# A third result buffer, an earlier state cast and four re-cut transfers and tiles in a hybrid decoder block

### Which function is being tuned?

```python
xn = rms_norm(x, norm_w)                        # x (4, 2048, 2048)
q, k, v, z_attn, z_ssd, xbc, dt_raw, gate_logits = split(xn @ w_in)
attn = dilated_mixture_attention(rope(q), rope(k), v)      # 3 groups x 8 heads of 128
y_attn = (attn * silu(z_attn)) @ w_attn_br
xs, bm, cm = split(silu(causal_depthwise_conv(xbc)))       # 64 heads of 64, 8 groups, state 128
# chunked scan, 8 chunks of 128 tokens a core and group
y_diag = einsum("bcgls,bcgjls,bcsgjp->bclgjp", cb, decay_in, xdt)
state  = state * chunk_decay + chunk_states
y_off  = einsum("bclgn,bcgjpn,bcgjl->bclgjp", cm, prev, exp(cs))
ssd = rms_norm((y_diag + y_off + xs * d_skip) * silu(z_ssd), ssd_norm_w)
merged = gates[0] * y_attn + gates[1] * (ssd @ w_ssd_br)
out = rms_norm(x + merged @ w_out, final_norm_w)
```

### What does the change do?

- The buffers t2 become three; the third takes half the place of wendT, which is split in two halves.
- In `pre`, ScalarE casts the state ahead of the eight exponentials of the next item; in `item`, TensorE does the diagonal product D ahead of the state product O, and VectorE t2 ahead of t1.
- The first gate tile (`za` 0) is computed block by block (`zb`), each 128 tokens after their transposition, in place of two times four blocks; its weights are requested at the very start.
- The attention output is loaded by two transfers at item 58 (before: 6 of 8 slices at item 58, 2 at item 63); buffers of the output weights move for it.
- The last output tile is multiplied, added, squared, scaled and stored in two halves of the columns.

```diff
...
         self.S = carve(43040, [128, 8, 512], F32)
-        self.wendT = carve(59424, [128, 8, 128], F32)
+        self.wendT = [carve(59424 + i * 2048, [128, 8, 64], F32) for i in range(2)]
         self.q1T = carve(63520, [128, 8, 64], F32)
...
         self.t1 = carve(97056, [128, 4, 128], F32)
-        self.t2 = [carve(99104 + i * 2048, [128, 4, 128], F32) for i in range(2)]
+        self.t2 = [carve(o, [128, 4, 128], F32) for o in (99104, 101152, 59424)]
         self.gst = carve(103200, [128, NO], BF16)
...
         self.Wo_a = carve(32768, [128, 2, D], BF16)
-        self.Wo_b = carve(59424, [128, 5, D], BF16)
+        self.Wo_b = [carve(o, [128, D], BF16) for o in (57376, 61472, 65568, 71712, 75808)]
         self.g0s = [self.mT[:, 14 + i, :] for i in range(2)]
-        self.AT = carve(43040, [128, 8, NO], BF16)
-        self.Wo_m = carve(43040, [128, 4, D], BF16)
+        self.AT = carve(43040, [128, 7, NO], BF16)
+        self.AT7 = carve(69664, [128, NO], BF16)
+        self.Wo_m = carve(40960, [128, 4, D], BF16)
         self.rs_bc = carve(81920, [128, NO], F32)
...
     for i in range(1, 4):
-        seq += [("xs", i), ("xq", i + 1), ("xt", i)]
-    seq += [("slot", ("za", 0, 0)), ("xs", 4), ("xq", 5), ("xt", 4), ("xs", 5), ("xq", 6), ("xt", 5), ("ze", ("za", 0, 0)),
-            ("xs", 6), ("xq", 7), ("xt", 6), ("xs", 7), ("xt", 7), ("tables",)]
+        seq += [("xs", i), ("xq", i + 1), ("xt", i), ("zb", i - 1)]
+    seq += [("xs", 4), ("xq", 5), ("xt", 4), ("zb", 3), ("xs", 5), ("xq", 6), ("xt", 5), ("zb", 4), ("ze", ("za", 0, 0)),
+            ("xs", 6), ("xq", 7), ("xt", 6), ("zb", 5), ("xs", 7), ("xt", 7), ("zb", 6), ("zb", 7), ("tables",)]
     za = [("za", n, h) for n in range(4) for h in range(2)]
...
     for n in range(1, 8):
-        seq += [("slot", za[n])] + work[n] + [("ze", za[n])]
+        seq += ([("slot", za[n])] if n > 1 else []) + work[n] + [("ze", za[n])]
     k = step_slots(0)
...
                 SP.wait_ge(*ev.at("ATd", 3))
-                SP.dma_start(out=m.AT[:, 0:6, :], in_=m.ATd[0:768, :].rearrange("(k p) t -> p k t", p=128)).then_inc(*ev.sig("at_front_landed", "AT", 0, by=16))
-            if q == 63:
-                SP.wait_ge(*ev.at("S_bf", 63))
-                SP.dma_start(out=m.AT[:, 6:8, :], in_=m.ATd[768:1024, :].rearrange("(k p) t -> p k t", p=128)).then_inc(*ev.sig("at_back_landed", "AT", 1, by=16))
+                SP.dma_start(out=m.AT, in_=m.ATd[0:896, :].rearrange("(k p) t -> p k t", p=128)).then_inc(*ev.sig("at_front_landed", "AT", 0, by=16))
+                SP.dma_start(out=m.AT7, in_=m.ATd[896:1024, :]).then_inc(*ev.sig("at_back_landed", "AT", 1, by=16))
         elif e[0] == "slot" and e[1][0] == "gate":
...
     SP.dma_start(out=m.fnw_b, in_=m.fnw_d[:, :].rearrange("p (a b) -> p a b", a=4)).then_inc(*ev.sig("fnw_landed", "fnw", by=16))
-    for tb in range(8):
+    for tb in range(7):
         SP.wait_ge(*ev.at("o scaled", tb))
...
             xres_load(tb + 2)
+    for hf in range(2):
+        SP.wait_ge(*ev.at("o scaled last", hf))
+        SP.dma_start(out=m.out[896:1024, hf * 1024:(hf + 1) * 1024].rearrange("t (a b) -> t a b", a=2), in_=m.obuf[1][:, 2 * hf:2 * hf + 2, :],
+                     ).then_inc(*ev.sig("out_stored1", "out", 7 + hf, by=16))
     SP.wait_ge(*ev.at("out", 6))
-    SP.wait_ge(*ev.at("out", 7))
+    SP.wait_ge(*ev.at("out", 8))
...
     def attn(kc, tt):
-        return m.AT[:, kc, tt * 512:(tt + 1) * 512]
+        return (m.AT[:, kc, :] if kc < 7 else m.AT7)[:, tt * 512:(tt + 1) * 512]
...
             x_transpose(e[1])
+        elif e[0] == "zb":
+            i = e[1]
+            wb = tile(("za", 0))
+            PE.wait_ge(*ev.at("xnT", i))
+            oap = bank(2 * (i // 4) + (i % 4) // 2)[:, (i % 2) * 256:(i % 2) * 256 + 256]
+            for kc in range(KC):
+                ins = PE.matmul(out=oap, lhsT=m.xnT[:, kc, NO + i * 128:NO + (i + 1) * 128], rhs=wb[:, kc, 0:256], start=(kc == 0), stop=(kc == KC - 1))
+            if i % 4 == 3:
+                ins.then_inc(*ev.sig("projected", "proj", ("za", 0, i // 4)))
+                free[2 * (i // 4)] = free[2 * (i // 4) + 1] = ("za", 0, i // 4)
         elif e[0] == "dt":
...
             if s[0] == "za":
-                if s[1] == 0:
-                    PE.wait_ge(*ev.at("xnT", 3 if s[2] == 0 else 7))
-                    PE.wait_ge(*ev.at("xnT", 2 if s[2] == 0 else 6))
                 token_major(s, [(NO + (4 * s[2] + i) * 128, 1) for i in range(4)], wb)
...
                 free[7] = ("S", q)
-            PE.wait_ge(*ev.at("S_bf", q))
-            wait_bank(6)
-            for pr in range(4):
-                ins = PE.matmul(out=bank(6)[:, pr * 128:(pr + 1) * 128], lhsT=m.S_bf[q % 2][:, pr * 128:(pr + 1) * 128], rhs=m.CT[b][:, cs],
-                                start=True, stop=True)
-            ins.then_inc(*ev.sig("y_state", "O", q))
-            free[6] = ("t1", q)
             PE.wait_ge(*ev.at("MT", q))
...
             free[5] = ("t2", q)
+            PE.wait_ge(*ev.at("S_bf", q))
+            wait_bank(6)
+            for pr in range(4):
+                ins = PE.matmul(out=bank(6)[:, pr * 128:(pr + 1) * 128], lhsT=m.S_bf[q % 2][:, pr * 128:(pr + 1) * 128], rhs=m.CT[b][:, cs],
+                                start=True, stop=True)
+            ins.then_inc(*ev.sig("y_state", "O", q))
+            free[6] = ("t1", q)
...
         wait_bank(*range(b0, b0 + 4))
+        if tb == 7:
+            for hf in range(2):
+                for kc in range(KC):
+                    for n in (2 * hf, 2 * hf + 1):
+                        ins = PE.matmul(out=bank(b0 + n), lhsT=m.mT[:, kc, tb * 128:(tb + 1) * 128], rhs=m.wo(kc, n), start=(kc == 0), stop=(kc == KC - 1))
+                ins.then_inc(*ev.sig("projected", "proj", "o last", hf))
+            continue
         for kc in range(KC):
...
         A.wait_ge(*ev.at("act", ("x", g, 3)))
-        if q >= 2:
-            A.wait_ge(*ev.at("ysq", q - 2))
+        if q == 2:
+            A.wait_ge(*ev.at("tm", HS[-1]))
+        if q >= 3:
+            A.wait_ge(*ev.at("ysq", q - 3))
         for pr in range(4):
-            ins = A.activation(out=m.t2[q % 2][:, pr, :], in_=m.xact[g % 2][:, pr, cs], func=AF.Copy, scale=cst[:, C_DSK + 4 * g + pr:C_DSK + 4 * g + pr + 1])
+            ins = A.activation(out=m.t2[q % 3][:, pr, :], in_=m.xact[g % 2][:, pr, cs], func=AF.Copy, scale=cst[:, C_DSK + 4 * g + pr:C_DSK + 4 * g + pr + 1])
         ins.then_inc(*ev.sig("x_skip", "skip", q))
...
             A.wait_ge(*ev.at("wend mm"))
-            A.activation(out=m.wendT, in_=bank(4, 2).rearrange("p (c j) -> p c j", c=8), func=AF.Copy).then_inc(*ev.sig("wend_stored", "wendT"))
+            for i in range(2):
+                ins = A.activation(out=m.wendT[i], in_=bank(4, 2).rearrange("p (c j) -> p c j", c=8)[:, :, 64 * i:64 * i + 64], func=AF.Copy)
+            ins.then_inc(*ev.sig("wend_stored", "wendT"))
             A.wait_ge(*ev.at("q1 mm"))
...
         elif e[0] == "pre" and e[1] >= -1:
+            if e[1] >= 0:
+                state_cast(e[1])
             q = e[1] + 1
...
                 ins.then_inc(*ev.sig("decay_exp", "E", q))
-            if e[1] >= 0:
-                state_cast(e[1])
         elif e[0] == "item":
...
     A.activation(out=m.rs_bc, in_=m.rs_bc, func=AF.Exp, scale=-0.5).then_inc(*ev.sig("y_rs", "rs_bc"))
-    for tb in range(8):
+    for tb in range(7):
         ss2 = m.stat[:, 80 + tb:81 + tb]
...
         A.activation(out=m.obuf[tb % 2], in_=m.xres[tb % 2], func=AF.Square, accum_out=ss2).then_inc(*ev.sig("o_squared", "o squared", tb))
+    A.wait_ge(*ev.at("out", 5))
+    for hf in range(2):
+        A.wait_ge(*ev.at("res last", hf))
+        A.activation(out=m.obuf[1][:, 2 * hf:2 * hf + 2, :], in_=m.xres[1][:, 2 * hf:2 * hf + 2, :], func=AF.Square, accum_out=m.stat[:, 87 + hf:88 + hf]).then_inc(*ev.sig("o_squared", "o squared last", hf))
...
                 V.tensor_tensor(out=m.S[:, g, :], in0=m.S[:, g, :], in1=bank(7), op=ALU.add).then_inc(*ev.sig("state_added", "S", q))
+            V.wait_ge(*ev.at("D", q))
+            V.wait_ge(*ev.at("skip", q))
+            V.tensor_tensor(out=m.t2[q % 3], in0=m.t2[q % 3], in1=bank(5).rearrange("p (r t) -> p r t", r=4), op=ALU.add).then_inc(*ev.sig("y_skip_added", "t2", q))
             V.wait_ge(*ev.at("O", q))
...
             V.tensor_tensor(out=m.t1, in0=bank(6).rearrange("p (r t) -> p r t", r=4), in1=m.Erow[q % 2], op=ALU.mult).then_inc(*ev.sig("y_state_scaled", "t1", q))
-            V.wait_ge(*ev.at("D", q))
-            V.wait_ge(*ev.at("skip", q))
-            V.tensor_tensor(out=m.t2[q % 2], in0=m.t2[q % 2], in1=bank(5).rearrange("p (r t) -> p r t", r=4), op=ALU.add).then_inc(*ev.sig("y_skip_added", "t2", q))
...
     V.wait_ge(*ev.at("fnw"))
-    for tb in range(8):
+    for tb in range(7):
         xr, ss2 = m.xres[tb % 2], m.stat[:, 80 + tb:81 + tb]
...
```

(32 more changed lines are left out.)

### What does the profiler show before the change?

How to read it: one execution, slowest core, us unless ns; L and a number is a source line. 1 busy time by engine, 2 the same in 40 slices (tenths; PEclk the granted TensorE clock), 3 DMA queues, 4 the chain that set the end, 5 groups by cost and what they waited for, 6 DMA issues and landing times.

```text
span 2670.8 us, 43641 instructions; the slowest of 8 cores (2646.3 to 2670.8 us)
## 1 busy us (share of the span) xinstructions
PE 2447.1 (92%) x14447; PEld 1328.4 (50%) x14668; DVE 1484.7 (56%) x1729; ACT 1229.0 (46%) x2682; POOL 846.2 (32%) x767
## 2 busy tenths in 40 slices
PE   4999999899899999999999988988989877999998
PEld 3765676566566544444444444433444433444443
DVE  3365465665675645866658577675866843111123
ACT  5422333333333364743357677776777766000001
POOL 1100000000000000100017777787767777233310
PEclk7999999999999999999999999999999989999999
DMA  9833434444434565444445747557565677765564
GB/s 218 203 57 67 79 63 94 98 80 94 98 80 90 102 119 102 97 96 79 83 84 118 151 94 148 131 135 134 116 149 119 139 135 169 193 143 113 110 171 136
DMA packets 141690, 312.76 MB, mean 117 GB/s; under 512 B 24352, under 2 KB 83744, under 8 KB 121376
## 3 DMA queue, kind: packets, MB, share of 16 engines
q0 software_dynamic: 25744, 155.46, 34.2%
q1 hardware_dynamic: 115728, 154.50, 20.6%
HBM read 420.27 MB, written 40.57 MB: 173 GB/s over the span
## 4 chain that ended last, share of the span: by engine, by line
PE 59%; DVE 10%; DMA 9%; ACT 9%; issue 8%; POOL 4%; SPq 1%; DVEq 0%; ACTq 0%; POOLq 0%; another core or an unknown queue 0%
PE ps L834 37%; PE ps L865 8%; PE ps L1142 4%; PE ps L1088 4%; DMA arena<-csd 3%; DVE arena L1629 2%; ACT arena L1384 2%; DMA Gd<-arena 2%; DMA arena<-x 2%; PE ps L985 1%; ACT arena L1215 1%; DMA arena<-Og 1%; DVE arena L1584 1%; POOL arena L1839 1%; ACT arena L1205 1%
## 5 line engine op out<-in xcount | busy, mean ns | idle before, releaser
L834 PE MATMUL ps<-xnT,wbf 128*128 128x512 bf16 x6980 | 1598.9, 385 | 18.5 <-issue 5.9
L834 PEld LDWEIGHTS ps<-xnT,wbf 128*128 128x128 bf16 x7168 | 701.0, 99 | 849.9 <-issue 62.3
L865 PE MATMUL ps<-wbf,xnT 128*128 128x256 bf16 x2880 | 326.0, 275 | 10.1 <-DVE xnT L1426 5.3
L1761 POOL DMA_DIRECT2D wbf<-wt x145 | 82.5, 569 | 743.0 <-PE ps L834 456.4
L865 PEld LDWEIGHTS ps<-wbf,xnT 128*128 128x128 bf16 x2880 | 302.9, 119 | 27.7 <-issue 12.1
L1629 DVE SCALAR_TENSOR_TENSOR arena<-arena,half 128x1024 f32<-128x1024 f32 x144 | 244.1, 1695 | 77.1 <-ACT arena L1333 66.1
L1172 ACT ACTIVATE arena<-arena 128x256 bf16<-128x256 f32 (+1 forms) x192 | 89.2, 465 | 277.6 <-DVE arena L1543 270.9
L1827 POOL TENSOR_TENSOR arena<-arena,cst_s 128x1024 f32<-128x1024 f32 x64 | 168.1, 2628 | 52.4 <-DMA arena<-csd 52.3
L1690 DVE TENSOR_TENSOR arena<-arena 128x1024 bf16<-128x1024 f32 x64 | 111.6, 1744 | 98.7 <-ACT arena L1384 98.7
L1629 DVE SCALAR_TENSOR_TENSOR arena<-arena,cst_s 128x1024 f32<-128x1024 f32 x120 | 154.2, 1285 | 19.3 <-ACT arena L1333 10.4
L1384 ACT ACTIVATE arena<-arena 128x128 f32<-128x128 f32 x512 | 155.9, 390 | 17.1 <-POOL arena L1827 17.1
(11 more groups left out here) (172 smaller groups left out, 2809.0 us busy)
## 6 DMA issues: line engine op xcount, KB each, us to landing
wbf<-wt POOLq DMA_DIRECT2D x136, 1024.0 KB, 10.0
arena<-csd SPq DMA_DIRECT2D x64, 512.0 KB, 6.3
arena<-x SPq DMA_DIRECT2D x16, 1024.0 KB, 13.6
arena<-ecd SPq DMA_DIRECT2D x128, 128.0 KB, 5.2
arena<-Og SPq DMA_DIRECT2D x32, 390.0 KB, 4.9
Og<-arena SPq DMA_DIRECT2D x64, 130.0 KB, 3.6
Gd<-arena SPq DMA_DIRECT2D x32, 256.0 KB, 6.4
arena<-Gd SPq DMA_DIRECT2D x32, 256.0 KB, 4.3
```

The source lines that it names most:

```text
L834: ins = PE.matmul(out=bank(b0 + tt), lhsT=wb[:, kc, ct * 128:(ct + 1) * 128], rhs=rhs(koff + kc, tt), start=(first and kc == 0), stop=(las ...
L865: ins = PE.matmul(out=oap, lhsT=m.xnT[:, kc, t0:t0 + d * 127 + 1:d], rhs=wb[:, kc, 0:256], start=(kc == 0), stop=(kc == KC - 1))
```

### How fast was the old version?

| | |
|---|---|
| time, median of 3 | 2677.52 us (2675.63 to 2973.31) |
| profiled execution | 2671.83 us, span of the slowest core 2670.8 us (cores 2646.3 to 2670.8) |
| TensorE busy | 2447.1 us, 92% |
| VectorE / ScalarE / GpSimd busy | 1484.7 / 1229.0 / 846.2 us |
| granted TensorE clock, mean of the cores | 0.967 to 0.973 |

### What was predicted before the run?

No feeding engine was taken as full; the order of the engines' work cost TensorE time. Terms 43 + 2 + 5 + 3 + 2 = 55 us took 2677.5 to 2622 us, range 2594 to 2657 us.

### What happened to the run time?

The kernel now needs 0.54% less time.

The changed kernel takes 2660.94 us (median; lowest 2658.75), the kernel before 2677.52 us in the same comparison. The ratio is 0.9946, with a 95% interval of 0.9931 to 0.9962: 14.5 us of 2677.52 us, about a quarter of the 55 us forecast. The measured 2660.94 us lie just outside the range of 2594 to 2657 us. Executions in which the cores of one die had a lower granted clock and took some per cent longer (2918.48 us here, 2973.31 us before) are left out of all ratios.

What follows compares the result with a forecast made beforehand.

Steps and rivals of the forecast that it cites:

- the waits only move to the mask chain, and 2660 us remains: In the scan: TensorE's waits shift to GpSimd's mask and the exponentials; called more likely than the slower kernel of 2697 us.
- the wait for the cast state: In the scan: TensorE's 86.7 us in 32 waits; casting ahead of the exponentials was to recover half, 43 us.
- a clock that falls less often: TensorE's clock: 2 us gained, added to the 43 us from the cast wait.
- None of them is full: Middle of the scan: TensorE busy 398.33 of 450 us, its feeding engines 314 to 339; order of work costs the time.
- adds nothing by itself: In the scan: third buffer removes ScalarE's 74.9 us wait for GpSimd's sum of squares; TensorE gains only through the cast term.
- The start: 5 us to be gained: First gate tile: two of four blocks move into gaps, about 5 us gained, with loads still close to the limit.
- strongest way to a slower kernel: Early weight load delays first x blocks; early cast holds exponentials, 0.3 us for each of 64 items; nothing recovered, 2697 us.
- The attention output: 3 us to be gained: Wait for the attention output: 7.6 us, of which 3 us was counted as gained.
- the loads behind come no earlier: Loads behind the attention output come no earlier relative to it, so only 3 us of the 7.6 us wait was counted.
- The last tile: 2 us forecast: Kernel's end: half the residual add (2.29 us) and square (1.91 us) leave the path for one small addition: 2 us.

### Why was the prediction wrong?

The direction was right and the size was not: 55 us were forecast, 14.5 us came (ratio 0.9946, interval 0.9931 to 0.9962). The forecast had named what came close to it, that "the waits only move to the mask chain, and 2660 us remains", but gave it no part in the sum.

The main cause of the measured gain is the third result buffer. With two buffers and all else as changed, the ratio to the kernel before was 1.0002 (0.9944 to 1.0059), so the gain was gone (what was left of it in the scan was lost again at the start), and the scan took 846.7 us (mean of the eight cores), against 836.5 us in the changed kernel and 827.8 to 830.6 us in five other profiles with three buffers. On one chip the mean span of the cores lay between 2651 and 2673 us with two buffers, and between 2636 and 2643 us with three buffers and the cast back in its old place. With the cast alone put back the ratio was 0.9935, with the two orders alone put back 0.9943: nothing lost. So the buffer is the only part of the scan's change whose removal cost time, 10 to 19 us of the scan.

- **The step that failed: the wait for the cast state, 86.7 us on the slowest core, of which half was to come back by casting ahead of the exponentials.** The wait did fall, from 73.9 to 25.2 us a core, which is the 43 us of the forecast and more. But inside the scan TensorE's waits of all kinds fell only from 81.5 to 70.8 us, and the scan shrank by 21.3 us (857.8 to 836.5). With the cast put back behind the exponentials the wait for it rose again to 53.6 us and the scan took 830.6 us, no more than before. So the place of the cast was a place to wait, not the reason for it. The forecast looked one wait ahead and discounted by half; it should have asked what TensorE would wait for next. The trace after names it: weights 12.0 us a core (GpSimd requests them behind its mask, in its order), ScalarE's scaled x 9.3, the gate's product on VectorE 6.1, the state sum 5.8, ScalarE's copy of the product of B and C 5.5. VectorE's wait for the exponentials rose from 86.9 to 126.0 us a core.

- **The clock: 2 us forecast for a clock that falls less often, about 10 us came.** The same matmuls of the scan were busy for 774.7 us before and 764.1 us after, at a mean granted clock of 0.956 and 0.969. This is half of the scan's 21.3 us. So of the 43 us of waiting only 10.7 us came, less than the scan's 21.3 us suggest.

- **What holds the scan.** "None of them is full" was said of ScalarE, VectorE and GpSimd at 314 to 339 of 450 us. That was the wrong reading of such shares: these engines work in a fixed order in a ring, each item passes through each of them several times, and such a ring can be the limit while every member is idle a quarter of the time. With GpSimd's mask cut to one head of eight (the decay values left out), the scan fell from 829.1 to 785.4 us, and TensorE's busy time from 1400 to 2200 us on core 3 rose from 743 to 767 of 800 us. Cutting the row loads in front of the mask to an eighth did nothing (829.1 us, against 827.8 and 829.3 us in two runs that left the scan alone). It is the engines' work, not the loads, that closes the ring. Whether the mask counts by its own time or by what it does to VectorE beside it was not separated.

- **The third buffer "adds nothing by itself".** That was wrong too. ScalarE's wait for GpSimd's squares, 76.2 us a core, was read as off the path, because TensorE did not wait for that write. But it was one turn of the ring: ScalarE's skip term came late by it, VectorE waited 81.7 us a core for the skip term, and GpSimd, ahead of its next squares, 153.7 us for what VectorE adds to it. ScalarE's next steps in order, the exponentials and the evictions, stood behind it too. With the third buffer ScalarE did not wait there, VectorE waited 40.3 us for the skip term, and GpSimd 105.0 us for VectorE; with all changed but two buffers kept, the three waits were 71.1, 80.4 and 141.4 us. Part of this was paid back. VectorE became slower: from 1400 to 2200 us it was busy 565.9 us with two buffers and 593.3 us with three (mean of the cores), and on one core its convolution taps ran beside GpSimd's instructions for 196 us with two and 225 us with three. The same 123 taps took 211 us before and 243 us after; with GpSimd's mask cut to an eighth they took 213 us. ScalarE's wait for these taps rose from 36.0 to 83.9 us, and that rise belongs to the early cast: with three buffers and the cast put back it was 36.1 us.

- **The start: 5 us to be gained, 8.1 us lost.** Computing the first gate tile block by block did what was forecast up to 59 us, then the 5 us went into a wait for the stores of the gate tiles: with the blocks and the old, later weight request the start took 213.4 us, with the whole old start 213.1 us. The loss is the early weight request. It makes the second x block land late (on core 3 ScalarE waits 9.62 us for it in place of 2.38), all later x blocks follow ScalarE's own pace of 5.1 us each, and the start ends 8 to 10 us later. The forecast had this in its strongest way to a slower kernel, and gave it no term of the sum. It also took the blocks as bound by the loads; after the second block they were bound by the chain of square, mean, power and scaling.

- **The attention output: 3 us to be gained, 0.5 us came.** The gap before the branches shrank by 9.8 us and the branches grew by 9.3 us. The next loads of that queue, of the scan's results, are asked for only when the last gate product is done, and TensorE reached them sooner: on core 3 it waited 8.09 us for them, where before the change it had waited 11.7 us for the attention output and then for nothing. The forecast said that the loads behind come no earlier, and should have drawn the full consequence.

- **The last tile: 2 us forecast, 3.1 us came.** The add and the square were each cut in half on the path, 1.22 and 1.06 us in place of 2.29 and 1.91; the store that ends the kernel is smaller as well.

What stays open: with two buffers the changed scan was still 11 us shorter than the scan before (846.7 and 857.8 us), yet neither the early cast nor the orders cost anything when put back with three buffers. The two may do the same work for each other; putting both back at once was not tried, and profiles of different chips are compared here, which differed by up to 9 us in scans that were the same code. Nor was it tested why the clock rose.

### What carries over to other kernels?

A wait that ends last does not measure what its removal brings: here 48.7 us of it went, and the waits of the scan fell by 10.7 us in all. Where several engines hand each item round in a fixed order, list the next wait of the same engine before counting half of the first. Count TensorE's own matmuls too: where its waits fell, their time fell with them (774.7 to 764.1 us), at a higher granted clock. A wait of an engine that seems off the path is not free when that engine's later steps in order feed the path: here removing it was worth more than moving the step that TensorE waited for. And a request moved to the very front competes with the first loads, which are the only ones with nothing to hide behind.

### What did the runs show of the hardware?

VectorE's time for one instruction depends on what GpSimd does meanwhile, and on where its operands lie. On core 3 of the changed kernel, from 1400 to 2200 us (minimum, median, maximum in ns):

```profile
L1738 DVE TENSOR_TENSOR arena<-ps,arena x58: 677/685/686, 1406.6 to 2192.2; 128x512 f32<-128x512 f32 x58
L1727 DVE TENSOR_TENSOR arena<-arena x52: 677/941/2853, 1404.6 to 2198.2; 128x512 f32<-128x512 f32 x52
L1654 DVE SCALAR_TENSOR_TENSOR arena<-arena,half x123: 1274/1985/3266, 1414.9 to 2142.8; 128x1024 f32<-128x1024 f32 x123
```

The product with one operand in PSUM takes 677 to 686 ns every time; the one of the same size with both operands in SBUF takes up to 2853 ns. The page "SBUF — State Buffer" of the Trainium skill, section "SBUF: two separate sides", says that VectorE instructions with two SBUF inputs and GpSimd instructions that read SBUF share one pair of ports, which whoever starts first holds for the whole instruction while the other blocks. The trace agrees: only the rows with two SBUF inputs stretch, and the taps' mean falls from 1977 to 1735 ns when GpSimd's mask is cut to an eighth. Of the 52 products with two SBUF inputs, 17 ran with no GpSimd instruction beside them and took 677 to 687 ns, and the other 35 took 1115 ns in the mean. The 58 with an operand in PSUM took 684 ns in the mean both beside a GpSimd instruction (35 of them) and alone.

TensorE's granted clock in the scan was higher where TensorE waited less: 0.956 with 81.5 us of waits, 0.969 with 70.8 us and 0.985 with 33.3 us (the kernel before, the changed kernel, the mask cut to an eighth). The same matmuls were busy for 774.7, 764.1 and 750.4 us.
